# A decoder layer on eight cores: weight blocks of own tokens in pairs of 512 columns, and the recurrence at other chunks

**Trace summary.** The page is one execution under the profiler, slowest core; times in us unless marked ns, Lnnn a source line. Parts: engine busy times, 40 slices in busy tenths (PEclk is TensorE's granted clock), DMA queues, the critical chain, the costliest instruction groups (busy, mean ns, idle before and its releaser), DMA issues.

```text
span 558.5 us, 6392 instructions; the slowest of 8 cores (554.9 to 558.5 us)
## 1 busy us (share of the span) xinstructions
PE 475.8 (85%) x2569; PEld 239.5 (43%) x2569; DVE 155.0 (28%) x317; ACT 138.3 (25%) x265; POOL 39.2 (7%) x45
## 2 busy tenths in 40 slices
PE   7999999989996996999999999766766676667657
PEld 6888988844352334565344343212221222122213
DVE  4798775531349573131012000000000000000000
ACT  5764664254540311325021110000000000000001
POOL 2080000000527000000000000000000000000000
PEclk8999999999999896899999999999999999999999
DMA  8999996589999999699999999999999999999994
GB/s 233 332 311 314 340 334 195 157 237 332 340 340 345 344 342 283 224 291 304 342 336 345 342 344 310 330 344 343 343 344 331 323 340 340 343 345 349 314 344 154
DMA packets 28877, 174.58 MB, mean 313 GB/s; under 512 B 3104, under 2 KB 5680, under 8 KB 9648
## 3 DMA queue, kind: packets, MB, share of 16 engines
q1 hardware_dynamic: 28528, 172.60, 92.7%
q10 hardware_dynamic: 320, 1.58, 1.0%
HBM read 173.90 MB, written 0.27 MB: 312 GB/s over the span
## 4 chain that ended last, share of the span: by engine, by line
DMA 52%; PE 40%; DVE 5%; ACT 1%; issue 1%; SPq 0%; DVEq 0%; ACTq 0%
DMA landing<-in_weights 23%; DMA late_landing<-in_weights 11%; DMA hi_landing<-in_weights 9%; PE main L1269 9%; DMA work_landing<-in_weights 8%; PE main L1262 6%; PE main L1264 6%; PE main L1263 6%; PE side L1480 3%; PE main L1274 3%; DVE y L1185 1%; DVE v_all L1093 1%; PE main L1377 1%; PE main L1372 1%; PE main L1367 1%
## 5 line engine op out<-in xcount | busy, mean ns | idle before, releaser
L1269 PE MATMUL side<-landing,h_late 128*64 128x512 f32 x232 | 55.0, 601 | 24.5 <-DMA landing<-in_weights 24.5
L990 DVE TENSOR_TENSOR mix<-q_sq_all 128x256 f32<-128x256 f32 x16 | 6.8, 425 | 243.2 <-ACT q_sq_all L826 243.2
L1262 PE MATMUL main<-w_hi,h_hi 128*128 128x512 f32 (+1 forms) x160 | 60.3, 377 | 2.2 <-DVE ring L948 2.1
L1264 PE MATMUL main<-w_hi,h_lo 128*128 128x512 f32 (+1 forms) x160 | 59.8, 374 | 0.0
L1263 PE MATMUL main<-ring,h_hi 128*128 128x512 f32 (+1 forms) x160 | 59.7, 373 | 0.0
L833 ACT ACTIVATE tok<-side,rstd 128x512 f32<-128x512 f32 x16 | 11.0, 687 | 180.6 <-PE side L1269 180.6
L1269 PE MATMUL main<-landing,mix 128*64 128x512 f32 x208 | 48.4, 599 | 8.4 <-DMA landing<-in_weights 8.4
L1269 PE MATMUL main<-landing,h_late 128*64 128x512 f32 x176 | 46.0, 641 | 1.5 <-DVEq L1097 1.5
L933 DVE TENSOR_TENSOR ring<-landing,w_hi 128x1024 fp32r<-128x1024 f32 x31 | 40.7, 1335 | 9.5 <-ACT w_hi L637 9.0
L1269 PEld LDWEIGHTS side<-landing,h_late 128*64 128x64 f32 x232 | 15.2, 136 | 63.9 <-issue 32.4
L1269 PE MATMUL side<-late_landing,h_late 128*64 128x512 f32 x112 | 26.8, 599 | 10.8 <-DMA late_landing<-in_weights 10.8
(11 more groups left out here) (278 smaller groups left out, 523.9 us busy)
## 6 DMA issues: line engine op xcount, KB each, us to landing
landing<-in_weights SPq DMA_DIRECT2D x85, 1024.0 KB, 15.3
late_landing<-in_weights SPq DMA_DIRECT2D x27, 1024.0 KB, 15.2
work_landing<-in_weights SPq DMA_DIRECT2D x19, 1024.0 KB, 15.4
hi_landing<-in_weights SPq DMA_DIRECT2D x18, 1024.0 KB, 15.6
landing<-in_weights SPq DMA_DIRECT2D x16, 512.0 KB, 9.9
landing<-in_w_kv SPq DMA_DIRECT2D x8, 272.0 KB, 5.1
du<-gate_rows ACTq DMA_DIRECT2D x1, 1024.0 KB, 11.9
work_landing<-in_weights SPq DMA_DIRECT2D x2, 512.0 KB, 13.2
```

The costliest lines, as they stand in the source:

```text
L990: dve.tensor_tensor(hid[:, f % 2], relu, relu, ALU.mult).then_inc(hid_ready, 1)
L1262: pe.matmul(o, hi, w_h, start=k == 0, stop=False)
L1264: return pe.matmul(o, lo, w_h, start=False, stop=k == KT - 1)
L1269: return pe.matmul(tiles(bank, CT)[rows], left, raw(c)[:, j * CT:(j + 1) * CT], start=first, stop=last)
```

**Timings so far.**

- median of two runs: 559.84 us
- profiled execution, its own time: 560.35 us
- span of its slowest core: 558.5 us (other cores from 554.9)
- PE busy: 475.8 us, 85%
- DVE, ACT busy: 155.0 us, 138.3 us
- DMA moved: 174.58 MB, mean 313 GB/s
- chain that ended last: DMA 52%, PE 40%, DVE 5%
- GB/s in 40 slices of 14 us: 314 to 340 in slices 2 to 6, then 195 157 237, 332 to 345 in slices 10 to 15, 283 224 291 304, then 310 to 349, last slice 154

**Computes.**

```python
p = rms_norm(x, norm1_g) @ w_in        # 2048 x 6416: cb cc cx | aq ak av | gq gk gv gz | gb ga
y_a = cb * conv3(cc * cx)              # short gated convolution, group norm
y_b = sliding_window_attention(aq, ak, av)          # 8 heads of 64, 2 key heads
q, k, v = silu(conv4(gq, gk, gv))
y_c = rms_norm(gated_delta_rule(q, k, v, gb, ga)) * silu(gz)   # 8 heads of 128
x = x + concat(y_a, y_b, y_c) @ w_out  # 2048 x 2048
x = x + relu(rms_norm(x) @ w_up) ** 2 @ w_down      # 2048 x 8192, 8192 x 2048
```

**Patch.** The own-token blocks of w_in are taken in pairs of 512 columns, 128 rows a chunk instead of 256: attention's query with the gate `cb`, both `gq`, `cc` with `cx`, both `gz`. The two matmuls of a chunk then have one left operand and two column blocks, instead of two row blocks and one column block. A turned pair comes from four transposes instead of from products with a folding matrix. w_out and w_down are paired likewise: the residual is added to the bank directly and then transposed for w_up, and the output leaves from the bank with one addition and one store, without copy and fold. Both key blocks of the recurrence come first, ahead of attention's keys and values. The steps of the recurrence stand at chunks 41 to 97 instead of 50 to 107, and `cb`, `elim` get buffers of their own. Bytes, number of chunks and sizes of the ring stay.

```diff
-    return [("gk", gd_k), ("gv", gd_v), ("kv", at_k),
-            ("gk", gd_k + NB), ("gv", gd_v + NB), ("aq", at_q),
-            ("gq", gd_q), ("gq", gd_q + NB),
-            ("cc", conv_w), ("cx", 2 * conv_w), ("cb", 0),
-            ("gz", gd_z), ("gz", gd_z + NB)]
...
+    return [("gk", [gd_k]), ("gk", [gd_k + NB]), ("kv", [at_k]), ("gv", [gd_v]), ("gv", [gd_v + NB]),
+            ("aq", [at_q, 0]), ("gq", [gd_q, gd_q + NB]), ("cc", [conv_w, 2 * conv_w]), ("gz", [gd_z, gd_z + NB])]
...
+    PAIRS = NCB // 2
+    C_OUT = START[NBLK]
+    C_MLP = C_OUT + len(QUADS) * PAIRS * CT
+    C_LAST_QUAD = C_MLP - PAIRS * CT
+    PER = CPB + CT
...
-    SILU_AT = {44: SILU, 45: 0, 46: 1, 47: 2, 48: 3, 49: LN_EXP, 72: SILU, 73: 4, 74: 5, 75: LN_EXP}
-    A_ROWS = A_KV + 8
+    SILU_AT = {34: SILU, 35: 0, 36: 1, 37: LN_EXP, 46: SILU, 47: 2, 48: 3, 49: LN_EXP, 77: SILU, 78: 4, 79: LN_EXP}
+    A_ROWS = A_KV + 7
 
     STAGED = CPB + 4
-    KT_AT, ROWS_AT, LN_SS_AT = [50, 53], 52, 55
-    QROWS_AT, EG_AT, BELOW_AT, LOG_AT, DEC_AT = 55, 57, 58, 61, 64
-    GRAM_AT, A_AT, VT_AT = [63, 66], [65, 67], [68, 70]
-    TT_AT, X_AT = 68, 68
-    ELIM_AT, ELIM_END = 70, 84
-    Y5_AT, U5_AT, Y6_AT, U6_AT = 87, 89, 91, 93
-    V0_AT, S_AT, KS_AT, V1_AT, O_AT, OSUM_AT, ROOT_AT = 95, 97, 99, 101, 103, 105, 107
+    ROWS_AT, QROWS_AT, EG_AT, BELOW_AT = 37, 42, 44, 45
+    KT_AT, LN_SS_AT, LOG_AT, DEC_AT = [41, 44], 47, 49, 52
+    GRAM_AT, A_AT, VT_AT = [48, 50], [54, 54], [57, 63]
+    ZERO_AT, TT_AT, X_AT = 53, 54, 54
+    ELIM_AT, ELIM_END = 59, 72
+    Y5_AT, U5_AT, Y6_AT, U6_AT = 77, 79, 81, 83
+    V0_AT, S_AT, KS_AT, V1_AT, O_AT, OSUM_AT, ROOT_AT = 85, 87, 89, 91, 93, 95, 97
...
-            return after(b) + (1 if b < AT_CC else 0)
+            return after(b) + 1
...
+                for n in range(PAIRS):
+                    if c == C_LAST_QUAD + CT * (n + 1):
+                        dve.wait_ge(chunk_done, c)
                         dve.wait_ge(x_back, 16)
-                        dve.tensor_tensor(x1[:, cols], tiles(x1_ps(n), CT), x_own[:, cols], ALU.add).then_inc(x1_added, 1)
-                        dve.wait_ge(x1_added, n + 1)
-                        dve.tensor_tensor(h2[:, cols], x1[:, cols], along(cols_b[:, N2 + n * CT:N2 + (n + 1) * CT], OWN),
+                        dve.tensor_tensor(x1[:, n], y_bank(n), x1[:, n], ALU.add).then_inc(x1_added, 1)
+                    if c == x1_slot(n):
+                        cols = slice(n * 2 * CT, (n + 1) * 2 * CT)
+                        dve.wait_ge(x1_turned, n + 1)
+                        dve.tensor_tensor(h2[:, cols].rearrange("p (j t) s -> p t j s", j=2),
...
-            for n in range(NHB):
-                dve.wait_ge(out_folded, n + 1)
-                cols = slice(n * CT, (n + 1) * CT)
-                dve.tensor_tensor(out_sb[:, cols], tiles(main[:, 0, n, 0:OW], CT),
-                                  x1[:, cols], ALU.add).then_inc(out_added, 1)
+            dve.wait_ge(chunk_done, CHUNKS)
+            dve.tensor_tensor(out_sb, down_bank(), x1[:, 0], ALU.add).then_inc(out_added, 1)
...
             def halo_quarter(c, j, k, bank):
 
-                rows = slice(k % 4 * QTR, (k % 4 + 1) * QTR)
-                return pe.matmul(tiles(bank, CT)[rows], h_late[:, k, 0:HALO], raw(c)[:, j * CT:(j + 1) * CT],
-                                 start=k < 4, stop=k >= KT - 4)
+                q = k % 2 * 2 + j
+                return pe.matmul(tiles(bank, CT)[q * QTR:(q + 1) * QTR], h_late[:, k, 0:HALO],
+                                 raw(c)[:, j * CT:(j + 1) * CT], start=k < 2, stop=k >= KT - 2)
...
-                for j in range(KPC):
-                    ins = own_half(c, h_own[:, KPC * i + j], j, main[:, b % 2, 1], i == 0, i == CPB - 1)
+                for j in range(2):
+                    ins = own_half(c, h_own[:, i], j, main[:, b % 2, 1], i == 0, i == KT - 1)
                 if kind in FOLDED:
                     ins.then_inc(chunk_done, 1)
                 elif i % 2:
 
                     for o in (c - 1, c):
-                        for j in range(KPC):
-                            ins = halo_quarter(o, j, KPC * (o % CPB) + j, main[:, b % 2, 0])
+                        for j in range(2):
+                            ins = halo_quarter(o, j, i + o - c, main[:, b % 2, 0])
                         ins.then_inc(chunk_done, 1)
...
+                quad, r = (c - C_OUT) // (PAIRS * CT), (c - C_OUT) % (PAIRS * CT)
+                n, t = r // CT, r % CT
+                if quad == 0 and n == 0 and t == 0:
+                    pe.wait_ge(pair_free, AT_C + 1)
+                    pe.wait_ge(cm_ln, 1)
+                if r == 0:
+                    if quad < 2:
+                        pe.wait_ge(mix_ready, quad + 1)
+                    else:
+                        pe.wait_ge(z_prod, quad - 1)
                 landed(c)
-                for j in range(KPC):
-                    k = QUADS[quad] * CT + i * KPC + j
-                    ins = own_half(c, mix[:, k], j, y_bank(n), quad == 0 and i == 0,
-                                   quad == len(QUADS) - 1 and i == CPG - 1)
+                for j in range(2):
+                    ins = own_half(c, mix[:, QUADS[quad] * CT + t], j, y_bank(n), quad == 0 and t == 0,
+                                   quad == len(QUADS) - 1 and t == CT - 1)
                 ins.then_inc(chunk_done, 1)
...
                 elif kind in FOLDED:
+                    for t in range(CT):
+                        ins = pe.transpose(ps[:, t * P:(t + 1) * P], tok[:, 1, t * P:(t + 1) * P], ident[:])
+                else:
                     pe.wait_ge(fold_ready, 1)
                     for t in range(CT):
-                        ins = pe.matmul(ps[:, t * OWN:(t + 1) * OWN], tok[:, 1, t * P:(t + 1) * P], fold[:],
-                                        start=True, stop=True)
-                else:
-                    pe.wait_ge(fold_ready, 2)
-                    for t in range(CT):
-                        pe.matmul(ps[:, (t + 1) * P - OWN:(t + 1) * P], tok[:, 1, t * P:(t + 1) * P], fold[:],
-                                  start=True, stop=True)
-                        ins = pe.matmul(ps[:, t * P + HALO:t * P + OWN], tok[:, 0, t * P:(t + 1) * P], fold4[:],
-                                        start=True, stop=True)
+                        to = turned_halo(b)[:, t]
+                        pe.transpose(to[:, :, P - OWN:P], tok[:, 1, t * P:(t + 1) * P], ident[:])
+                        ins = pe.matmul(to[:, :, HALO:P - OWN], tok[:, 0, t * P:(t + 1) * P],
+                                        fold.rearrange("p (j s) -> p j s", j=2), start=True, stop=True)
                 ins.then_inc(blk_turned, 1)
...
+                for n in range(PAIRS):
                     if c == x1_slot(n):
 
-                        pe.wait_ge(y_copied, n + 1)
-                        if n == 0:
-                            pe.wait_ge(z_silu, 2)
+                        pe.wait_ge(x1_added, n + 1)
                         for t in range(CT):
-                            ins = pe.matmul(x1_ps(n)[:, t * OWN:(t + 1) * OWN], y_sb2[:, n, t * P:(t + 1) * P],
-                                            fold[:], start=True, stop=True)
-                        ins.then_inc(x1_summed, 1)
-                if c == x1_slot(NCB - 1) + 5:
-                    pe.wait_ge(x1_reduced, 1)
-                    for rows in (slice(0, OWN), slice(OWN, P)):
-                        ins = pe.matmul(main[rows, 0, 1, 0:1], x1_ss, ones[:, 0:1], start=True, stop=True)
+                            ins = pe.transpose(side[:, n, t * P:(t + 1) * P], x1[:, n, t * P:(t + 1) * P], ident[:])
+                        ins.then_inc(x1_turned, 1)
...
                             pe.wait_ge(gdn_ksq, 1)
                         for n, (h, m) in enumerate(mine):
                             ins = pe.transpose(head(side_ps(0), n), key(h, m), ident[:])
                         ins.then_inc(gdn_kT, 1)
                     if c == GRAM_AT[i]:
-                        if i:
-                            pe.wait_ge(gdn_A, 1)
-                        else:
-                            pe.wait_ge(gdn_ksq, 2)
+                        pe.wait_ge(gdn_ksq, 2)
                         for n, (h, m) in enumerate(mine):
-                            ins = product(head(side_ps(0), n), key(h, m), key(h, m))
+                            ins = product(head(side_ps(i), n), key(h, m), key(h, m))
                         ins.then_inc(gdn_gram, 1)
...
                 if f > 0:
-                    for n in range(NHB):
-                        for i in range(CPG):
-                            c = down_at(f - 1) + n * CPG + i
-                            down_chunk(c, f - 1, n, i)
-                            side_work(c)
-            for n in range(NHB):
-                pe.wait_ge(down_copied, n + 1)
-                for t in range(CT):
```

(138 more changed lines are left out.)

207 lines of the change are left out of this document (89 added, 118 removed).

**Effect.** Faster: a run takes 2.4% less time than it did.

The changed kernel took 0.976 of the time of the kernel before (95% interval 0.9741 to 0.9779): 559.5 us before (median of ten runs) become 546.4 us (median of six). The profiled executions took 560.35 and 546.52 us, their slowest cores span 558.5 and 544.5 us.

The account below looks back on a forecast made before the run. TensorE was taken to bound the first forty chunks and the second dip, the weights everything after 266 us. 559.8 - 6 - 3.4 - 3 - 1.5 + 6.3 + 3 gave 555.2 us, range 546 to 564.

Parts of the forecast that it names:

- the sum of TensorE's own time ahead of the second dip: TensorE up to the dip's end: savings of 6, 3.4 and 3 us against losses of 6.3 and 3 us.
- the second dip: Stretch from 210 to 238 us where the ring is full behind TensorE's recurrence; the part of the transfers that can move.
- The bound after 266 us: After 266 us the weights bound the kernel, 272 us at a DMA share of 0.99; no TensorE saving counts there.
- the first dip's cause: First forty chunks: TensorE sets the pace, ring slots come free too slowly, DMA engines move 195 GB/s against 335 later.
- the size of the second: 7.0 us of transfers lost from 210 to 238 us, and 3 to 4 us in the next two stretches.
- That the first dip stays as it is: First forty chunks: same ring and products per chunk, so roughly 17 us of lost transfer time stay.
- Four pair blocks in place of eight single ones save some waits: TensorE ahead of the second dip's end: fewer waits for the copied block, a gain of 3 us.
- The two waits of 9.1 us on VectorE: TensorE's waits on v_all and du, 4.6 + 4.5 us: two thirds expected to go, a gain of 6 us.
- The lower clock, half of 6.8 us to come back: Granted clock of 0.62 and 0.89 in two 14 us stretches costs 6.8 us; fewer gaps give back 3.4 us.
- Loss of 3 us by a crowded VectorE: Attention, convolutions and elimination crowd VectorE in the same chunks: a loss of 3 us.
- Loss of 6.3 us by steps that end ten chunks earlier: Recurrence ends 10 chunks earlier, so a stall there finds the ring's front 6.3 us less far: a loss.
- The end, 1.5 us: Kernel's end: folding matmuls go (1.94 us in the chain) and one store is larger, a gain of 1.5 us.

**Why the prediction was right in direction and too small.**

555.2 us were forecast, a gain of some 4.6 us; the gain was 13.4 us (0.976 of 559.5), an outcome that had been given a chance of 0.17. The main cause of the outcome is that TensorE goes from chunk 40 to chunk 108 in 128.7 us instead of 148.7 (slowest cores), so that the full ring no longer holds back the weights between 205 and 275 us: that stretch rose from 287 to 335 GB/s, 10.0 us. The other parts are 3.1 us of a broadcast moved out of the weights' way, and 1.4 us at the end.

The step that failed is the sum of TensorE's own time ahead of the second dip. It was put at 6 + 3.4 + 3 = 12.4 us saved less 6.3 + 3 = 9.3 us lost, 3.1 us net. TensorE saved 20 us: turning and folding, in a term of 3, gave 9.0, and neither loss was there. So the whole dip closed, where the sum had room for a third of it.

- **The bound after 266 us, the first dip's cause and the size of the second: right.** The weights bound the kernel from there, at 338 and 339 GB/s from 290 to 500 us; the second dip had 10.6 us to give, where 7.0 and 3 to 4 were worked out; and TensorE sets the first forty chunks, which end at 115.7 us both times.
- **That the first dip stays as it is: missed.** From 98 to 112 us 158 GB/s became 229, because the 1 MB broadcast of the gate rows, issued at chunk 37 instead of 52, now moves there. No term of the sum had it. In the kernel before, this move alone brought nothing (ratio 0.9995, 0.9962 to 1.0027): a saving in bytes counts only where bytes are the limit, and in that kernel the full ring took it back. It counts once the second dip is closed: with the broadcast issued at chunk 46 of the changed kernel, behind the first dip, the weights lost 2.7 us from 130 to 205 us.
- **"Four pair blocks in place of eight single ones save some waits", 3 us: mis-sized.** The saving was not in waits but in the turning itself: 12.8 us of TensorE became 3.8. The products with the folding matrix are float32 and leave two records each; a transpose leaves one; and a pair of blocks needs as many instructions as one block did, so 96 records became 32. The rows of the folding lines stood in the trace before and were not read.
- **The two waits of 9.1 us on VectorE (for the values and for the eliminated blocks), two thirds to go: nearly right in size.** Both went, others came (2.9 us on ScalarE the longest), and TensorE's idle time from chunk 40 to 108 fell from 12.5 to 7.1 us, 5.4 against 6.
- **The lower clock, half of 6.8 us to come back: too low.** At the place of the wait for the eliminated blocks the granted clock was 0.62 and 0.89 in two stretches of 14 us before, a mixture of 1.2 and 2.4 GHz; in the changed kernel it was 0.88 in one, on the slowest core, which costs 14 x 0.12 = 1.7 us, so some 5 of the 6.8 us came back, and on five of the eight cores it did not fall there at all. Before, it fell while TensorE stood still for VectorE, from 209.4 to 213.95 us. With the elimination and the later steps put back to their old chunks it fell there again, within a wait of 5.0 us, and once more behind the 32-wide products (0.88, 0.74 and 0.89 in three stretches of 14 us). This agrees with the Trainium skill, "TensorE: Matmul & The Clock Gate", Part 1: The HAM clock gate, which says that activity releases the throttle and that the idle engine has 1.2 GHz. Waits and clock are one cost, and should have been counted as one.
- **Loss of 3 us by a crowded VectorE: wrong in sign.** With the elimination and the later steps back at chunks 70 to 107 TensorE waited 5.0 us and 2.2 us for VectorE and took 137.9 us from chunk 40 to 108, against 128.1 in the unaltered changed kernel (another chip, same ratio to the kernel before). The likely reason is that, at the earlier chunks, TensorE has more work of its own while VectorE eliminates; no run tests this by itself.
- **Loss of 6.3 us by steps that end ten chunks earlier: not there.** The arithmetic held TensorE's total work fixed and the dip open. It also took 0.94 us a chunk for all chunks; those from 77 to 87, where the stall would now fall, carry the halo's narrow matmuls in the changed kernel, 1.87 + 1.0 us for two, so ten of them are worth 1.4 us of front and not 6.3. The elimination and later steps ten chunks later brought no gain while turning was cheap (0.9755, 0.968 to 0.983, against 0.9753), and were slower, not faster, with the turning made as full products, each twice (560.1 against 552.0 us on one chip).
- **The end, 1.5 us: right** (from the last weights' landing 5.7 us before, 4.3 after).

With better terms the sum would still have missed, to the other side: it adds savings of TensorE as if each counted until the end, and 20 us were saved where the dip had 10.6 to give. The time is the larger of two limits: what the DMA engines still must move after the first dip, and how soon TensorE frees the ring on its way to chunk 108. The kernel before was about 10 us over on the second. Put back to the old chunks, the later steps alone made TensorE's way 9.8 us longer and left the time at 0.9755 of the kernel before; turning with full products, each made twice, alone made it 4.9 us longer, at 0.9745; both made it 16.7 us longer, at 0.9883, with the stretch from 205 to 275 us at 304 GB/s on the median core and 276 on the slowest. Each part alone was enough but for some 2 us at most; together they left slack. Where the last 1.2% with both undone comes from is known in part: 1.3 us at the end, and a TensorE still 4.1 us faster on that way than in the kernel before.

**What to carry to other kernels.**

In a kernel that streams weights through a ring, follow the last engine chunk by chunk: a saving counts only up to the point where the ring is no longer full, and two savings that each reach it are worth little more than one. Price the small matmuls that turn and fold blocks, and a wait together with the clock that it costs. A large transfer that is no weight belongs in a stretch where the ring is full, and is worth moving only when no later stretch takes the gain back: moved alone in the kernel before it brought nothing (0.9995).

**What the runs showed of the hardware.**

- A float32 transpose of 128 x 128 took 287 and 292 ns by the record, a float32 product with a right side of only 64 or 32 columns 291 and 262 ns, and the product left two such records, also with a right side of 128 columns (16 products with the identity left 32). The records overlap: 96 of them took 12.8 us of TensorE in the kernel before and 11.4 with the turning made as full products, each twice, 32 took 3.8 in the changed kernel, so 0.12 to 0.13 us each: it is mainly the number of records that counts here. Four tiles of a block with halo took 1.9 us of TensorE before, of a pair of such blocks 1.3 us. The Trainium skill, "TensorE: Matmul & The Clock Gate", Part 4: PE-mode transpose, gives about 275 ns for a bf16 transpose in a kernel; this trace has nearly the same for float32, a median of 272 ns for the transposes of the recurrence's key and value blocks.
- Turning with twice as many full products used 7.6 us more of TensorE but made its way from chunk 40 to 108 only 4.9 us longer (medians of cores, on two chips). Its clock did not fall near 190 us on any of the eight cores, where in the unaltered changed kernel it fell on three and, on another chip, on five: work that fills a gap is partly free.
- Two other chips ran the same kernel before in 566.5 and 565.8 us against 559.5, with the ratio of the change the same (0.9753 on one of them, and 0.976): the first 84 us alone cost some 2 us more there. What makes the rest of the difference was not looked into.
